# Sample products of a decoder trunk with 32 stationary columns or 32 rows in place of padded ones

### Which function is being tuned?

```python
DEPTH = 2; D_MODEL = 2048; SEQ = 256; DEC_BATCH = 8; DEC_SEQ = 4; HEAD_DIM = 128
H_A = 4; H_B = 4; H_C = 8; D_FF = 4 * D_MODEL

def chunk(S, xs):                      # gated delta, per head; samples start from their own state S
    qc, kc, vc, gc, bc = xs
    G = jnp.cumsum(gc, axis=-1)
    dec_in = jnp.exp(jnp.where(incl, G[..., :, None] - G[..., None, :], -jnp.inf))
    A = jnp.where(strict, dec_in, 0.0) * bc[..., :, None] * jnp.einsum('bhid,bhjd->bhij', kc, kc)
    gam = jnp.exp(G)
    rhs = jnp.concatenate([(bc * gam)[..., None] * kc, bc[..., None] * vc], axis=-1)
    sol = lax.linalg.triangular_solve(eye + A, rhs, left_side=True, lower=True, unit_diagonal=True)
    W, Ut = sol[..., :HEAD_DIM], sol[..., HEAD_DIM:]
    U = Ut - jnp.einsum('bhid,bhde->bhie', W, S)
    o = gam[..., None] * jnp.einsum('bhid,bhde->bhie', qc, S) + jnp.einsum(
        'bhij,bhje->bhie', jnp.einsum('bhid,bhjd->bhij', qc, kc) * dec_in, U)
    ...

def _layer(x, pos, st, lp):
    h = _rmsnorm(x, lp['norm_mix_pre'])
    y, new_st = _token_mixers(h, pos, st, lp)    # w_in, the 16 heads, w_out
    x = x + _rmsnorm(y, lp['norm_mix_post'])
    h = _rmsnorm(x, lp['norm_mlp_pre'])
    u = jnp.square(jax.nn.relu(jnp.einsum('btd,df->btf', h, lp['w_up'])))
    x = x + _rmsnorm(jnp.einsum('btf,fd->btd', u, lp['w_down']), lp['norm_mlp_post'])
    return x, new_st
```

### Which lines change?

The samples' products take only the 32 columns or the 32 rows that carry data, and what is written and read after them shrinks to 32 partitions. In a delta head, one product of the samples' keys with their keys and queries (64 moving columns) takes the place of two. `NS` is 32.

```diff
@@ linear_head, steps 2 and 3 (retention and mLSTM, 16 heads; the weight sum in PC for mLSTM alone)
-                    mm(PE_[:, 384:416], KS4, q[:, SEQ:T]).then_inc(sem("scores"), 1)
+                    mm(PE_[0:NS, 384:416], k[:, SEQ:T], q[:, SEQ:T]).then_inc(sem("scores"), 1)
...
-                    i = mm(PF[:, SEQ:T], U_[:, 2], SC[:, 384:416], False, True)
+                    i = mm(PF[:, SEQ:T], U_[0:NS, 2], SC[0:NS, 384:416], False, True)
...
-                        i = mm(PC[:, SEQ:T], ONES[:], SC[:, 384:416], False, True)
+                        i = mm(PC[:, SEQ:T], ONES[0:NS], SC[0:NS, 384:416], False, True)
@@ gdn_head (16 heads), slot 2
-                    stationary = (k[:, 0:HD], k[:, HD:SEQ], KS4)
-                    for (a, b, m), kt in zip(TILES, stationary):
-                        i = mm(PC[:, a:b], kt, k[:, a:b])
-                    i.then_inc(sem("gdn_kk"), 1)
+                    for a, b, m in TILES[0:2]:
+                        mm(PC[:, a:b], k[:, a:b], k[:, a:b])
+                    mm(PC[0:NS, SEQ:T + NS].rearrange("p (a c) -> p a c", a=2), k[:, SEQ:T], QK2[:, :, SEQ:T]).then_inc(sem("gdn_kk"), 1)
 
                     pe.wait_ge(sem("head_log"), n + 1)
-                    for (a, b, m), kt in zip(TILES, stationary):
-                        i = mm(PF[:, a:b], kt, q[:, a:b])
+                    for a, b, m in TILES[0:2]:
+                        i = mm(PF[:, a:b], k[:, a:b], q[:, a:b])
                     i.then_inc(sem("scores"), 1)
@@ gdn_head, ROOT_SLOT + 1 and + 2
-                    for (a, b, m), xt in zip(TILES, (XM[:, 0:HD], XM[:, HD:SEQ], XM_S)):
-                        i = mm(PD[:, a:b], xt, XT[:, a:b])
-                    i.then_inc(sem("gdn_root_square"), 1)
+                    for a, b, m in TILES[0:2]:
+                        mm(PD[:, a:b], XM[:, a:b], XT[:, a:b])
+                    mm(PD[0:NS, SEQ:T], XM_S[0:NS, 0:NS], XT[0:NS, SEQ:T]).then_inc(sem("gdn_root_square"), 1)
...
-                    mm(PC[:, T:T + NS], NX_S, Q2[:, SEQ:T]).then_inc(sem("gdn_root_inverse"), 1)
+                    mm(PC[0:NS, T:T + NS], NX_S[0:NS, 0:NS], Q2[0:NS, SEQ:T]).then_inc(sem("gdn_root_inverse"), 1)
@@ gdn_head, slots 20 and 26
-                    mm(PC[:, HD:2 * HD], RS4, RHS[:, 1]).then_inc(sem("gdn_us"), 1)
+                    mm(PC[:, HD:2 * HD], RS4[0:NS], RHS[0:NS, 1]).then_inc(sem("gdn_us"), 1)
...
-                    mm(PF[:, SEQ:T], U_[:, 2], SC[:, SEQ:T], False, True).then_inc(sem("gdn_out"), 1)
+                    mm(PF[:, SEQ:T], U_[0:NS, 2], SC[0:NS, SEQ:T], False, True).then_inc(sem("gdn_out"), 1)
@@ VectorE, as one example of several; the others and one copy of ScalarE shrink in the same way
-                    stt(SC[:, SEQ:T], PF[:, SEQ:T], SCALE, SC[:, SEQ:T], ALU.mult, ALU.mult).then_inc(sem("gdn_scores"), 1)
+                    stt(SC[0:NS, SEQ:T], PC[0:NS, SEQ:T], SCALE, SC[0:NS, SEQ:T], ALU.mult, ALU.mult).then_inc(sem("gdn_scores"), 1)
```

More of the change, by code:

```diff
@@ L1189, in gdn_head @@
                     fn(TR[:, 0:2].rearrange("p a b -> p (a b)"), PE_[:, 0:SEQ]).then_inc(sem("gdn_root_inverse_kept"), 1)
-                    fn(RS4.rearrange("p (r t) -> p r t", t=NS), PC[:, T:T + NS].unsqueeze(1).to_broadcast([128, 4, NS]))\
+                    fn(RS4[0:NS].rearrange("p (r t) -> p r t", t=NS), PC[0:NS, T:T + NS].unsqueeze(1).to_broadcast([NS, 4, NS]))\
                         .then_inc(sem("gdn_root_inverse_kept"), 1)
@@ L1537, in linear_head @@
                         stt(SC[:, 0:384], PE_[:, 0:384], SCALE, LW[:, 0:384], ALU.mult, ALU.mult).then_inc(sem("mls_probs"), 1)
-                        stt(SC[:, 384:416], PE_[:, 384:416], SCALE, LW[:, 384:416], ALU.mult, ALU.mult)\
+                        stt(SC[0:NS, 384:416], PE_[0:NS, 384:416], SCALE, LW[0:NS, 384:416], ALU.mult, ALU.mult)\
                             .then_inc(sem("mls_probs"), 1)
@@ L1547, in linear_head @@
                         stt(SC[:, SEQ:384], PE_[:, SEQ:384], SCALE, dm[:, 0:HD], ALU.mult, ALU.mult).then_inc(sem("ret_probs"), 1)
-                        stt(SC[:, 384:416], PE_[:, 384:416], SCALE, dm[:, SEQ:T], ALU.mult, ALU.mult)\
+                        stt(SC[0:NS, 384:416], PE_[0:NS, 384:416], SCALE, dm[0:NS, SEQ:T], ALU.mult, ALU.mult)\
                             .then_inc(sem("ret_probs"), 1)
@@ L1599, in gdn_head @@
                     for j, (a, b, m) in enumerate(TILES):
-                        stt(AM[:, a:b], PC[:, a:b], CUR[:, j, 1:2], DX[:, a:b], ALU.mult, ALU.mult).then_inc(sem("gdn_A"), 1)
+                        kk = PC[0:m, T:T + NS] if j == 2 else PC[:, a:b]
+                        stt(AM[0:m, a:b], kk, CUR[0:m, j, 1:2], DX[0:m, a:b], ALU.mult, ALU.mult).then_inc(sem("gdn_A"), 1)
                     dve.wait_ge(sem("gdn_A"), 3 * (nk + 1))
@@ L1615, in gdn_head @@
                     tt(sc, sc, con["c_causal"][:].unsqueeze(1).to_broadcast([128, 2, HD]), ALU.mult).then_inc(sem("gdn_probs"), 1)
-                    tt(SC[:, SEQ:T], SC[:, SEQ:T], con["c_causal_s"][:], ALU.mult).then_inc(sem("gdn_probs"), 1)
+                    tt(SC[0:NS, SEQ:T], SC[0:NS, SEQ:T], con["c_causal_s"][0:NS], ALU.mult).then_inc(sem("gdn_probs"), 1)
                 if INVERSE_SLOT <= t < INVERSE_SLOT + 2 * LEVELS:
@@ L1637, in gdn_head @@
                     dve.wait_ge(sem("gdn_kept"), 6 * (nk + 1))
-                    stt(RHS[:, 1], PC[:, 0:HD], CUR[:, 2, 1:2], V_[:, 2], ALU.mult, ALU.subtract).then_inc(sem("gdn_rhs_s"), 1)
+                    stt(RHS[0:NS, 1], PC[0:NS, 0:HD], CUR[0:NS, 2, 1:2], V_[0:NS, 2], ALU.mult, ALU.subtract).then_inc(sem("gdn_rhs_s"), 1)
                 if t == 23:
```

### What does the profiler show before the change?

How to read it: one execution, slowest core, us unless ns; L and a number is a source line. 1 busy time by engine, 2 the same in 40 slices (tenths; PEclk the granted TensorE clock), 3 DMA queues, 4 the chain that set the end, 5 groups by cost and what they waited for, 6 DMA issues and landing times.

```text
span 3140.6 us, 67376 instructions
## 1 busy us (share of the span) xinstructions
PE 3083.8 (98%) x23220; PEld 3005.6 (96%) x23220; DVE 1891.1 (60%) x3914; ACT 1569.0 (50%) x3660; POOL 85.4 (3%) x163
## 2 busy tenths in 40 slices
PE   8999999999999999999999999999999999999998
PEld 7999999998999999999989999999989999999997
DVE  6677776656545545455576777766565454454555
ACT  5477775545333334334455777755453333343343
POOL 1100000000000000000001000000000000000000
PEclk9999999999999999999999999999999999999999
DMA  6554445553544544545445444455535445444444
GB/s 210 175 155 139 142 140 160 165 184 125 171 160 162 170 163 161 164 164 168 150 134 181 147 146 140 140 164 158 171 127 169 161 162 170 163 162 165 164 165 154
DMA packets 267257, 499.98 MB, mean 159 GB/s; under 512 B 34528, under 2 KB 39936, under 8 KB 267072
## 3 DMA queue, kind: packets, MB, share of 16 engines
q1 hardware_dynamic: 244224, 443.64, 43.9%
q0 software_dynamic: 14784, 51.05, 4.6%
q10 hardware_dynamic: 8064, 2.80, 0.3%
HBM read 475.38 MB, written 22.01 MB: 158 GB/s over the span
## 4 chain that ended last, share of the span: by engine, by line
PE 93%; DVE 3%; ACT 2%; issue 1%; DMA 1%; DVEq 0%; ACTq 0%; SPq 0%; POOLq 0%
PE PU L521 80%; PE PABCD L521 5%; PE PE_ L521 3%; PE PF L521 3%; PE PABCD L524 1%; PE PE_ L524 1%; ACT Y L905 1%; DVE WL L1309 1%; ACT AE L905 0%; DMA RAW<-in_w 0%; ACT WH L905 0%; ACT CB L905 0%; DVE Y L1329 0%; DMA NG<-in_ng 0%; DVE AE L1682 0%
## 5 line engine op out<-in xcount | busy, mean ns | idle before, releaser
L521 PE MATMUL PU<-HH,WH 128*128 128x288 f32 x4000 | 1241.3, 310 | 22.7 <-DVE HL L1314 19.4
L905 ACT ACTIVATE WH<-RAW 128x512 fp32r<-128x512 f32 x1669 | 961.7, 620 | 563.8 <-PE PU L521 424.8
L1309 DVE TENSOR_TENSOR WL<-RAW,WH 128x512 fp32r<-128x512 f32 x1668 | 1076.2, 687 | 266.0 <-ACT WH L905 252.8
L521 PE MATMUL PU<-HL,WH 128*128 128x288 f32 x4000 | 1184.0, 296 | 0.0
L521 PE MATMUL PU<-HH,WL 128*128 128x288 f32 x4000 | 1180.7, 295 | 0.0
L521 PEld LDWEIGHTS PU<-HH,WH 128*128 128x128 f32 x4000 | 755.3, 189 | 61.3 <-issue 51.5
L521 PE MATMUL PU<-UH,WH 128*128 128x288 f32 x2560 | 759.9, 297 | 2.7 <-DVE UL L1484 1.9
L521 PEld LDWEIGHTS PU<-HL,WH 128*128 128x128 f32 x4000 | 756.0, 189 | 4.0
L521 PEld LDWEIGHTS PU<-HH,WL 128*128 128x128 f32 x4000 | 756.1, 189 | 0.0
L521 PE MATMUL PU<-UL,WH 128*128 128x288 f32 x2560 | 756.0, 295 | 0.0
L521 PE MATMUL PU<-UH,WL 128*128 128x288 f32 x2560 | 753.5, 294 | 0.0
(11 more groups left out here) (275 smaller groups left out, 2302.1 us busy)
## 6 DMA issues: line engine op xcount, KB each, us to landing
RAW<-in_w SPq DMA_DIRECT2D x1669, 256.0 KB, 3.8
SIN<-in_sin POOLq DMA_DIRECT2D x32, 512.0 KB, 5.0
out_sout<-Y POOLq DMA_DIRECT2D x32, 512.0 KB, 5.4
BC<-gate_rows POOLq DMA_DIRECT2D x32, 304.0 KB, 4.6
AUX<-in_aux POOLq DMA_DIRECT2D x32, 152.0 KB, 3.5
X<-in_x SPq DMA_DIRECT2D x4, 576.0 KB, 8.5
out_y<-X SPq DMA_DIRECT2D x8, 288.0 KB, 2.1
out_sout<-SOUT ACTq DMA_DIRECT2D x32, 64.0 KB, 2.4
```

What stands on the lines that cost most here:

```text
L521: return nc.tensor.matmul(out, lhsT, rhs, start=start, stop=stop, skip_group_check=True)
L905: return nc.scalar.activation(out, in_, f, **kw)
L1309: tt(WL[s % 2][:, k], RAW[c][:], WH[s % 2][:, k].bitcast(F32), ALU.subtract).then_inc(sem("lo_ready"), 1)
```

### How fast was the old version?

| | |
|---|---|
| time before, median of 3 (lowest to highest) | 3144.97 us (3144.32 to 3145.48) |
| the profiled execution: its time, its span | 3142.19 us, 3140.6 us |
| mean granted TensorE clock | 0.993 |
| PE busy (share of the span, instructions) | 3083.8 us (98%, 23220) |
| PEld busy | 3005.6 us (96%, 23220) |
| DVE (VectorE) busy | 1891.1 us (60%, 3914) |
| ACT (ScalarE) busy | 1569.0 us (50%, 3660) |

### What was expected?

The prediction took TensorE to bound the kernel where the change acts. It summed +16 us for 120 small products and -2 us for 16 removed query products to +14 us, 3159 us, range 3150 to 3167.

### Did it help?

Slower: a run takes 0.74% more time than it did.

| | before | after |
|---|---|---|
| median (lowest to highest) | 3144.64 us (3142.59 to 3145.48) | 3167.23 us (3165.66 to 3167.42) |
| profiled execution: time, span | 3142.19 us, 3140.6 us | 3165.66 us, 3164.1 us |

The ratio is 1.0074, with a 95% interval of 1.0062 to 1.0086; the medians differ by 22.6 us, the spans of the two profiled executions by 3164.1 - 3140.6 = 23.5 us. The clock granted to TensorE is the same, 0.993.

What follows compares the result with a forecast made beforehand.

Steps and rivals of the forecast that it cites:

- TensorE sets the time here, so the loss goes nearly whole into it: Head work between gapless unit products: TensorE, 93% of the chain that ended last, passes head-product changes nearly whole into time.
- Leaving the full shape and coming back costs 0.09 us each: Each of 120 small products, alone between full shapes, pays 0.09 us on entry and again on return, 0.18 us together.
- The shorter load of the 64 narrow ones, and the earlier end of a short product, give back an estimated 0.05 us: At the 120 small products: an estimated 0.05 us comes back against the 0.18 us for changing shape.
- 0.13 us for each of the 120: Net price of each small product in linear, mLSTM and delta heads: 120 x 0.13 = +16 us.
- The removed query product gives back 0.14 us: In 16 delta heads the query product goes away, a full-shape product of 32 columns each: 16 x 0.14 = -2 us.
- The way to the other side: Lone small products change shape without wait; narrow and removed ones save 6.7 us, kernel 3138 us; faster by over 0.2%: 0.07.

### Why the direction was right and the size too small

The change made the kernel 22.6 us slower, 3167.23 us against 3144.64 us (ratio 1.0074, interval 1.0062 to 1.0086). The forecast was 14 us slower, 3159 us, with a range of 3150 to 3167 that ends just below the measured time.

**The main cause.** 120 small products that stood in the full 128*128 shape of the array now stand alone in a shape of 32 rows, 32 columns or both, between full-shape products. At each visit TensorE starts late on the way in and on the way out, and the weights are not loaded under the product in front: padded, the first load started 109 ns ahead of its matmul in most of these products, and now it starts 1 to 2 ns ahead in all of them. The number that shows it: cutting 56 of these products to 32 rows, and changing nothing else, brought the kernel to 3164.67 us, 17.6 us over the kernel before on the same chip; cutting the same 56 to 96 rows cost nothing (3146.80 against 3147.09 us). With small products issued twice in a row, the second of a pair cost 0.06 us (32*32) or 0.22 us (32*128 with 128 moving columns), where the first adds 0.29 and 0.60 us to a place without any small product: the visit is paid, not the product. The Trainium skill, TensorEngine Tiling (Array Packing), section Tiling Modes, says that changing the tiling mode drains TensorE. The trace agrees in that the first record of a small product starts 205 ns after the last full one's instead of 112 ns.

**TensorE sets the time here, so the loss goes nearly whole into it: right.** TensorE's busy time grew by 24.0 us and the span by 23.5 us, while VectorE's busy time moved from 1891.1 to 1890.2 us.

**Leaving the full shape and coming back costs 0.09 us each: right for the way in, incomplete as a price.** It was read from transposes of 128 moving columns with 32 stationary ones. The 93 ns on the way in were measured in all small shapes. The way out cost 89 ns more behind a product with 128 stationary columns, and 9 ns more behind one with 32 stationary and 32 moving columns.

**"The shorter load of the 64 narrow ones, and the earlier end of a short product, give back an estimated 0.05 us", so 0.13 us for each of the 120: this step failed.** The 56 products with 32 rows keep 128 stationary columns, so nothing of their load got shorter, and it now lies open: first to second record 132 ns instead of 31, second to the next full product 201 instead of 112. The earlier end gave nothing back either: in the full shape the load of the next product had started under the small one, and behind 32 rows it starts together with its own matmul. Measured by the starts, each of the 32 that multiply scores by values (32 moving columns) lost 0.306 us, each of the 8 weight sums, which stand behind another small product, 0.225 us, and each of the 16 with 128 moving columns 0.384 us. That is 32 x 0.306 + 8 x 0.225 + 16 x 0.384 = 17.7 us, where 56 x 0.13 = 7.3 us had been put down. For the lone narrow ones the estimate was close: 0.147 us for 32*32, 0.150 us for 128*32. The Trainium skill, TensorE: Matmul & The Clock Gate, section LDWEIGHTS, says that a load's time goes with the stationary columns and not with the rows. The trace agrees in the main: load records take 191 ns for 128*128, 182 ns for 32*128 and 108 ns for 128*32, though the last falls by less than in proportion to the columns.

**The removed query product gives back 0.14 us: too small as well, 0.226 us.** With the two products joined but the full shape kept, the burst that holds them (slot 2 of a delta head) fell from 1.605 to 1.378 us (median of 16) and the kernel took 3143.93 against 3147.09 us (ratio 0.9992, interval 0.9982 to 1.0001, so in the time itself the gain is not clear of the noise). The 0.14 us was the distance of starts across the small product alone; but a weight product that follows a float32 product of 128 moving columns directly starts 0.03 us after its second record, and behind a small one 0.11 us after it. The narrow shape then cost the joined product 0.205 us, and the burst of the changed kernel came to 1.583 us.

**The sum by measured prices:** 17.7 (32 rows) + 32 x 0.147 (32*32) + 16 x 0.150 (scores, 128*32) + 16 x 0.205 (joined) - 16 x 0.226 (removed) = 17.7 + 4.7 + 2.4 + 3.3 - 3.6 = 24.5 us. The span grew by 23.5 us. The two traces show where the rest is: the head work stands in 528 stretches between unit products, the 112 stretches that hold a changed product grew by 24.4 us together, and the other 416, whose products are the same, shrank by 0.9 us. Why those shrank was not run on its own.

**The way to the other side,** that a lone small product would change shape without a wait, did not come about: none of the 120 changed shape without it.

### What carries over to other kernels?

Count how often the array changes its shape, not how much of it a product leaves idle: a lone product of 32 rows or columns between full ones cost 0.15 to 0.2 us (32 stationary columns) or 0.31 to 0.38 us (128) more than the same product padded. Keep such products padded, or put those of one shape next to each other so that the way in and out is paid once; here that was run only with the same product twice. When pricing a shape from another row of the trace, match stationary columns and moving columns, since what the earlier product used to hide is part of the price.

### What was not expected of the hardware?

- 96 rows behave as 128, which before the run was only one of two possibilities: 112, 33 and 109 ns between starts around a 96*128 product of 32 moving columns, against 112, 31 and 112 ns for 128*128 and 205, 132 and 201 ns for 32*128.
- Within one small shape the load is hidden again, even for products in the same place of the array: in a pair of 32*128 products (128 moving columns) the starts inside it stand 213, 112 and 112 ns apart, in a pair of 32*32 products 52, 32 and 32 ns.
- A full-shape small product costs more at the end of a burst of float32 products than its own two records show: 0.226 us against 0.14 us.
- Behind another small product the full shape loses its advantage in part: there the two records of a 128*128 product of 32 moving columns stand 111 ns apart instead of 31, and cutting it to 32 rows costs 0.225 us instead of 0.306 us.
